# Score products on 64 rows of the array, in pairs of banks

## The diff under test

The four heads' queries are stored like the keys, two heads one above the other, without zero rows. A head's scores are a matmul on its own 64 rows, written to a bank of its own: two heads fill banks 0 and 1, or 2 and 3, in turn. A second semaphore tells that the second bank is full, and VectorE reads both banks in one instruction. A query chain is evicted by one instruction of 128 partitions instead of two of 64. Dense chains and value products share banks 4 to 7 in turn. In the score tile the order of head and key block is exchanged for two-block tiles. The diff, with "..." between its parts:

```diff
 LAG = 2
 
 ALLB = (0, 1, 2, 3, 4, 5, 6, 7)
-DENSEB = (5, 6, 7)
-SB = (0, 1, 2)
-PVB = (3, 4)
+BESIDEB = (4, 5, 6, 7)
+SB = (0, 2)
 
 
 W_ORDER = (["k2", "q2", "v2", "k1", "v1", "q1", "k0", "v0", "q0", "pz0", "pz1", "po0", "po1",
...
             for key, first, _ in PIECES[gi][slot]:
                 if first == 0:
                     n += 1
-                    B.take(key, DENSEB, "act" if n % 2 else "dve")
+                    B.take(key, BESIDEB, "act" if n % 2 else "dve")
             if slot < len(TILES[gi]):
                 B.take(("s", gi, slot), SB, "dve")
             for u in units_in(gi, slot):
                 for key in out_tiles(gi, u):
-                    B.take(key, PVB, "act" if gi == 2 else "dve")
+                    B.take(key, BESIDEB, "act" if gi == 2 else "dve")
     for j in range(8):
         for T in range(4):
             if j == 0:
...
     es = ExitStack()
     with es:
         arena = es.enter_context(nc.sbuf_tensor("arena", [128, ARENA_KB * 256], F32))
-        psf = [es.enter_context(nc.psum_tensor("psf%d" % i, [128, 512], F32)) for i in range(8)]
+        psum = es.enter_context(nc.psum_tensor("psum", [128, 8 * 512], F32))
+        psf = [psum[:, i * 512:(i + 1) * 512] for i in range(8)]
 
         def V(off_kb, nbytes, dt=F32, pat=None, **kw):
             off = int(off_kb * KB)
...
 
         q_at, k_at, v_at = {2: 56, 1: 128, 0: 56}, {2: 72, 1: 180, 0: 72}, {2: 88, 1: 190, 0: 80.5}
         n_blk = {gi: (blocks(gi) + 1) * DIL[gi] for gi in (2, 1, 0)}
-        Qz = {gi: V(q_at[gi], 16 * KB, BF16, "p (h t) -> p h t", h=4) for gi in q_at}
+        Q2 = {gi: V(q_at[gi], 8 * KB, BF16, "p (c t) -> p c t", c=2) for gi in q_at}
         KT = {gi: V(k_at[gi], 512 * n_blk[gi], BF16, "p (c b t) -> p c b t", c=2, t=128) for gi in k_at}
         Vb = {gi: V(v_at[gi], 768 * n_blk[gi], BF16, "p (b n) -> p b n", n=384) for gi in v_at}
         V_COL = (0, 64, 192, 256)
...
         btab_in = {gi: sem("btab_in%d" % gi) for gi in (2, 1, 0)}
         ptab_in, grp_in, wat_in, wo_in = sem("ptab_in"), sem("grp_in"), sem("wat_in"), sem("wo_in")
         gmlp_in, gfin_in = sem("gmlp_in"), sem("gfin_in")
-        eps_set, ones_set, zero_set = sem("eps_set"), sem("ones_set"), sem("zero_set")
+        eps_set, ones_set = sem("eps_set"), sem("ones_set")
+        second_full = [sem("second_full%d" % i) for i in range(2)]
         squared, logged, rstd_done, xn_done, uthl_done = sem("squared"), sem("logged"), sem("rstd_done"), sem("xn_done"), sem("uthl_done")
         pt_done, ln_done, rcp_done, at_done = sem("pt_done"), sem("ln_done"), sem("rcp_done"), sem("at_done")
         merged_done, hb_done, squared2, ms_done, r2_done = sem("merged_done"), sem("hb_done"), sem("squared2"), sem("ms_done"), sem("r2_done")
...
                 last[b] = max(n, last.get(b, 0))
             for b, n in sorted(last.items()):
                 e.wait_ge(ps_done[b], n)
+
+        def scores_full(e, key):
+
+            b, _ = at[key]
+            full(e, key)
+            e.wait_ge(second_full[b // 2], score_turn[key])
+            return psum[:, b * 512:(b + 2) * 512].rearrange("p (h n) -> p h n", h=2)
+
+        score_turn = {}
+        for key in at:
+            if key[0] == "s":
+                score_turn[key] = 1 + sum(at[k][0] == at[key][0] for k in score_turn)
 
         def claim(e, key):
             b, n = at[key]
...
 
             for gi in (2, 1, 0):
                 d, nb = DIL[gi], blocks(gi)
-                Q, K, Vg = Qz[gi], KT[gi], Vb[gi]
+                Q, K, Vg = Q2[gi], KT[gi], Vb[gi]
                 t0 = first_tile[gi]
 
-                def key_block(c, r, j):
-                    return K[:, c, r * (nb + 1) + j, :]
+                def key_block(hh, c, r, j):
+                    return K[64 * hh:64 * hh + 64, c, r * (nb + 1) + j, :]
 
                 for slot in range(SLOTS[gi]):
                     for key, first, end in PIECES[gi][slot]:
...
                         r, p, js = TILES[gi][slot]
                         if slot == 0:
                             emptied(pe, group_chains(gi))
-                            pe.wait_ge(zero_set, 4 if gi == 2 else 8)
+                            if gi == 2:
+                                emptied(pe, [k for k in INPUT if at[k][0] in (1, 3)])
                         key = ("s", gi, slot)
-                        ps = claim(pe, key)
+                        first_bank = at[key][0]
+                        claim(pe, key)
                         qb = r * nb * 128
                         if len(js) == 2:
-                            for i, (j, m) in enumerate(((nb, nb), (0, 1))):
-                                inst = pe.matmul(ps[:, i * 256:(i + 1) * 256], lhsT=key_block(p, r, j),
-                                                 rhs=Q[:, 2 * p:2 * p + 2, qb + (m - 1) * 128:qb + m * 128], start=True, stop=True)
+                            cuts = ((nb, nb, nb), (0, 1, 1))
                         else:
-                            j = js[0]
-                            lo, hi = max(j, 1), min(j + 1, nb)
-                            n = 256 * (hi - lo + 1)
-                            inst = pe.matmul(ps[:, 0:n], lhsT=key_block(p, r, j),
-                                             rhs=Q[:, 2 * p:2 * p + 2, qb + (lo - 1) * 128:qb + hi * 128], start=True, stop=True)
-                        inst.then_inc(ps_full[at[key][0]], 1)
+                            cuts = ((js[0], max(js[0], 1), min(js[0] + 1, nb)),)
+                        o = 0
+                        for j, lo, hi in cuts:
+                            n = 128 * (hi - lo + 1)
+                            for hh in range(2):
+                                inst = pe.matmul(psf[first_bank + hh][:, o:o + n], lhsT=key_block(hh, p, r, j),
+                                                 rhs=Q[64 * hh:64 * hh + 64, p, qb + (lo - 1) * 128:qb + hi * 128], start=True, stop=True)
+                                if j == cuts[-1][0]:
+                                    inst.then_inc(ps_full[first_bank] if hh == 0 else second_full[first_bank // 2], 1)
+                            o += n
                     for u in units_in(gi, slot):
                         last = [t for t, uu in UNITS[gi] if uu == u][0]
                         if u == 0:
...
                                 pT = pTl[(t0 + 2 * u + h // 2) % NPT]
                                 for i, j in enumerate((1, 0)):
                                     inst = pe.matmul(ps[:, h * 128:(h + 1) * 128], lhsT=Vg[:, j * 16 + u, V_COL[h]:V_COL[h] + 128],
-                                                     rhs=pT[:, i * 256 + (h % 2) * 128:i * 256 + (h % 2) * 128 + 128],
+                                                     rhs=pT[:, (h % 2) * 256 + i * 128:(h % 2) * 256 + i * 128 + 128],
                                                      start=i == 0, stop=i == 1)
                             inst.then_inc(ps_full[at[key][0]], 1)
                         elif gi == 1:
...
                                     if 0 < j < 4:
                                         o, q, n = (j - 1) * 128, hh * 256, 256
                                     elif j == 4:
-                                        o, q, n = 384, hh * 128, 128
+                                        o, q, n = 384, hh * 256, 128
                                     else:
-                                        o, q, n = 0, 256 + hh * 128, 128
+                                        o, q, n = 0, hh * 256 + 128, 128
                                     inst = pe.matmul(ps[:, o:o + n], lhsT=Vg[:, j * 4 + r, V_COL[h]:V_COL[h] + 128], rhs=pT[:, q:q + n],
                                                      start=j == 1, stop=j == 0, skip_group_check=True)
                                 inst.then_inc(ps_full[at[key][0]], 1)
...
                 inst.then_inc(ps_full[at[key][0]], 1)
 
             pe.wait_ge(ptab_in, 64)
+            emptied(pe, [("s", 0, n) for n in range(len(TILES[0]))])
             emptied(pe, [k for k in BESIDE[0] if k[0] == "pz"])
             pe.wait_ge(wat_in, 16)
             for j in range(8):
...
                 _, gi, c, T = key
                 d = DIL[gi]
                 n = 512 // d
-                out = []
-                for hh in range(2):
-                    rows = slice(64 * hh, 64 * hh + 64)
-                    dst = Qz[gi][rows, 2 * c + hh, :].rearrange("p (r i) -> p r i", r=d)[:, :, n * T:n * T + n]
-                    out.append((rows, dst, lambda ps: ps[:, 0:512].rearrange("p (i r) -> p r i", r=d)))
-                return out
+                dst = Q2[gi][:, c, :].rearrange("p (r i) -> p r i", r=d)[:, :, n * T:n * T + n]
+                return [(slice(0, 128), dst, lambda ps: ps[:, 0:512].rearrange("p (i r) -> p r i", r=d))]
             if kind == "v":
                 _, gi, n0, n1 = key
                 n = n1 - n0
...
                         if slot == 0:
                             dve.wait_ge(btab_in[gi], 16)
```

(25 more changed lines are left out.)

## The computation

```python
q, k, v, pz, ga, gp = jnp.split(rmsnorm(x) @ w_in, offs, axis=-1)
# per head group g: 4 heads of 64, dilation d in (1, 4, 16), blocks of 128 queries, 256 keys
s = einsum('znqhd,znkhd->znhqk', qb, kb) * (64 ** -0.5)
s = where(valid, s + bias, -inf)
o = einsum('znhqk,znkhd->znqhd', exp(s - logsumexp(s)), vb)
# the groups' outputs are then weighted by their denominators and merged
```

## The kernel as it stood

| What | Before |
|---|---|
| time, median of 3 runs (range) | 989.38 us (989.14 to 990.97) |
| profiled execution: time / span of the slowest core | 988.85 us / 986.9 us |
| spans of the eight cores | 985.6 to 986.9 us |
| granted TensorE clock | 0.998 to 0.999 of full speed |
| TensorE (PE) busy | 949.7 us, 96% |
| TensorE weight loads (PEld) busy | 503.7 us, 51% |
| VectorE (DVE) busy | 595.2 us, 60% |
| ScalarE (ACT) busy | 356.9 us, 36% |
| GpSimd (POOL) busy | 48.9 us, 5% |
| chain that ended last | PE 91%, ACT 3%, DMA 2%, issue 2%, DVE 2% |

### Its profile

One profiled execution on the slowest core, in us unless ns is written; L12 is line 12 of the kernel. 1 busy time (PEld: TensorE's weight loads), 2 busy tenths in 40 slices (PEclk: granted clock), 3 DMA queues, 4 the chain that ended last, 5 costly groups with the idle time before them and its releaser, 6 DMA issues.

```text
span 986.9 us, 16344 instructions; the slowest of 8 cores (985.6 to 986.9 us)
## 1 busy us (share of the span) xinstructions
PE 949.7 (96%) x5402; PEld 503.7 (51%) x5402; DVE 595.2 (60%) x824; ACT 356.9 (36%) x630; POOL 48.9 (5%) x67
## 2 busy tenths in 40 slices
PE   2899999999999999999999999999999999999997
PEld 1457877476776544444444444444444444444443
DVE  4795155687786443344477438475674848475587
ACT  4785177545776322222233330211102030201443
POOL 2211110102001000000000000000000000000000
PEclk9999999999999999999999999999999999999999
DMA  9973321303241950102394820504022050500034
GB/s 229 316 225 65 46 63 23 66 17 33 46 60 25 199 162 0 23 11 34 71 250 85 133 39 1 86 1 72 14 40 47 1 86 1 86 1 1 22 150 171
DMA packets 37823, 74.02 MB, mean 75 GB/s; under 512 B 22000, under 2 KB 22000, under 8 KB 35696
## 3 DMA queue, kind: packets, MB, share of 16 engines
q0 software_dynamic: 10368, 32.08, 21.3%
q1 hardware_dynamic: 27376, 40.90, 13.7%
HBM read 92.47 MB, written 8.39 MB: 102 GB/s over the span
## 4 chain that ended last, share of the span: by engine, by line
PE 91%; ACT 3%; DMA 2%; issue 2%; DVE 2%; SPq 0%; DVEq 0%; ACTq 0%; POOLq 0%
PE psf L436 67%; PE psf L480 8%; PE psf L484 6%; PE psf L491 3%; PE psf L562 1%; DMA arena<-xh 1%; DMA arena<-w_in 1%; PE psf L514 1%; PE psf L628 1%; ACT arena L759 1%; PE psf L556 1%; PE psf L576 1%; PE psf L594 1%; PE psf L611 1%; PE psf L505 1%
## 5 line engine op out<-in xcount | busy, mean ns | idle before, releaser
L436 PE MATMUL psf<-arena 128*128 128x512 bf16 x3072 | 663.7, 379 | 0.0
L436 PEld LDWEIGHTS psf<-arena 128*128 128x128 bf16 x3072 | 300.4, 98 | 361.5
L880 ACT ACTIVATE arena<-psf 128x512 f32<-128x512 f32 x128 | 76.4, 597 | 309.1 <-PE psf L436 309.1
L1084 DVE SCALAR_TENSOR_TENSOR arena<-psf,arena 128x512 f32<-128x512 f32 x224 | 166.9, 750 | 29.7 <-PE psf L436 10.9
L1072 DVE SCALAR_TENSOR_TENSOR arena<-psf,arena 128x512 bf16<-128x512 f32 x128 | 88.5, 692 | 135.4 <-ACT arena L880 135.4
L480 PE MATMUL psf<-arena 128*128 128x512 bf16 (+1 forms) x480 | 113.6, 378 | 5.3 <-DMA arena<-w_in 4.7
L1042 DVE TENSOR_TENSOR arena<-psf,arena 128x512 f32<-128x512 f32 x64 | 44.3, 692 | 96.6 <-PE psf L436 96.6
L865 ACT ACTIVATE arena<-psf 128x512 f32<-128x512 f32 x64 | 38.1, 597 | 118.4 <-PE psf L436 118.4
L836 ACT ACTIVATE arena<-arena 128x512 bf16<-128x512 f32 (+1 forms) x98 | 59.8, 618 | 29.5 <-DVE arena L1004 18.7
L480 PEld LDWEIGHTS psf<-arena 128*128 128x128 bf16 x480 | 45.2, 98 | 49.3 <-issue 7.8
L484 PE MATMUL psf<-arena 128*128 128x256 bf16 x552 | 65.9, 273 | 0.0
(11 more groups left out here) (74 smaller groups left out, 474.2 us busy)
## 6 DMA issues: line engine op xcount, KB each, us to landing
arena<-xh SPq DMA_DIRECT2D x48, 512.0 KB, 12.9
arena<-w_m POOLq DMA_DIRECT2D x16, 1024.0 KB, 13.4
arena<-w_in POOLq DMA_DIRECT2D x20, 512.0 KB, 10.2
y<-arena SPq DMA_DIRECT2D x15, 512.0 KB, 2.6
arena<-w_out POOLq DMA_DIRECT2D x1, 2048.0 KB, 19.4
arena<-btab SPq DMA_DIRECT2D x3, 512.0 KB, 3.9
arena<-w_po POOLq DMA_DIRECT2D x4, 384.0 KB, 6.7
arena<-gmix_b SPq DMA_DIRECT2D x1, 512.0 KB, 8.9
```

Source lines behind the costliest of these rows:

```text
L436: inst = pe.matmul(o, lhsT=l, rhs=r, start=i == 0, stop=i == len(pairs) - 1)
L880: act.activation(out=rtmp[no % 2], in_=w512(ps), func=AF.Relu).then_inc(relu_done, 1)
L1084: dve.scalar_tensor_tensor(out=hbuf[s][:, hs], in0=w512(full(dve, key)), scalar=r2[:, s:s + 1], in1=hbuf[s][:, hs], op0=ALU.mult, op1=ALU. ...
```

## Forecast, written ahead of the run

TensorE was taken to bound the kernel throughout (949.7 of 986.9 us busy). The sum 989.4 + 20.6 (shape visits) - 10.5 (overlap) - 2 (evictions) + 1 (banks) gave about 998 us; predicted 997 us, range 980 to 1011.

## Timing with the edit

New time over old: 1.0109, so slower.

The changed kernel takes 1000.73 us (median of 4 runs, the lowest 999.99) against 989.33 us before: a ratio of 1.0109, with a 95% interval of 1.0089 to 1.0129. It is slower by some 11 us. The profiled execution took 1001.02 us, with spans of 997.2 to 999.4 us on the eight cores at granted clocks of 0.996 to 0.999, so the clock plays no part.

The account below looks back on a forecast made before the run.

Parts of the forecast that it names:

- TensorE bounds the stage, so the array time of each score tile counts: Attention stages: score matmuls stand back to back with other TensorE work; score tiles occupy some 21 us of array time before.
- Two halves on different rows may run at the same time and save 10.5 us: Score matmuls: pairs on 64 rows with half the columns take 10.5 us if simultaneous; one after the other saves nothing.
- Each visit to another shape costs 0.21 us, 20.6 us for 98 tiles: Score tiles between full-width matmuls: changing the array's shape costs about 0.21 us in and out, 20.6 us for 98.
- The strongest way to the other side: Score tiles: a change of rows alone costs nothing and the halves overlap, about 978 us; chance 0.2.
- Net of the rows, therefore, about 10 us: Score tiles in the attention stages: 20.6 us added for visits, less 10.5 us saved by overlapping halves.
- Query evictions in one instruction give 2 us back in the input stage: Input stage, VectorE and ScalarE nearly full: one query eviction instruction instead of two gives an estimated 2 us back.
- Two score buffers and shared banks may cost 1 us: Bank plan: two score buffers instead of three, and shared banks, may add 1 us.
- its rival with a costly change of shape and no overlap: Score tiles: the shape switch costs time and the halves do not overlap, about 1008 us; no separate chance given.

## Looking back

### Why the prediction was right, and which term was mis-sized

The forecast was 997 us (980 to 1011), slower; the measured time is 1000.7 us, against 989.3 before. The loss has two causes of about one size: the scores' 64-row matmuls cost more array time than they save, since TensorE goes to the 64-row shape and back for each score tile, and dense chains (the projections computed beside the attention) now wait for banks that they share with value products (probabilities times values). With only the 64-row scores undone (128-row matmuls on zero-padded queries, new banks kept) the changed kernel took 995.4 us, so the rows account for 5.3 of the 11.4 us (1000.7 less 989.3). With only the sharing of four banks put into the kernel before, it took 994.6 us, 5.8 more. The attention stages alone, from the first score matmul to the first pooling matmul, give the same: 186.2 us before, 198.2 after (all cores but one), 192.5 with the rows undone and 192.0 with the sharing alone. The split is that of rows put on top of the new banks; 64-row scores with the old banks were not run.

- *TensorE bounds the stage, so the array time of each score tile counts.* Right. The attention stages grew from 186.4 to 198.2 us on the slowest core, the rest did not move.
- *Two halves on different rows may run at the same time and save 10.5 us.* Right. Two matmuls of 279 ns took 0.28 us together; with both heads put on the same 64 rows the kernel took 1009.5 us, 8.8 more.
- *Each visit to another shape costs 0.21 us, 20.6 us for 98 tiles.* Right, though read from products of 64 columns rather than 64 rows. In the traces a visit costs 0.09 to 0.11 us in and 0.10 to 0.11 us out. One extra 64-row matmul per tile in the kernel before made it 18.6 us slower; half as many visits in the changed kernel, with as many matmuls, made it 10.9 us faster, 0.22 us each. The strongest way to the other side, a change of rows that costs nothing, is thereby ruled out.
- *Net of the rows, therefore, about 10 us.* Right as array time: TensorE was busy 9.4 us longer in the attention stages (190.0 against 180.6). Too high as time of the kernel, since part of the cost fell where TensorE would have waited. Its waits were 11.7 us with the rows undone and are some 8 us with them; 2.3 us of the difference are waits for exponentials ahead of the value products of dilation 16. So 5.3 us remained.
- *Query evictions in one instruction give 2 us back in the input stage.* Wrong; at most 0.7 us came. That stage ended at 122.4 us on the slowest core, against 121.6, and in the mean of the eight cores at 120.9 against 121.6. The queries evicted there are all ScalarE's, and the fuller engine is VectorE. Between 50 and 75 us ScalarE fell from 22.00 to 18.28 us; VectorE was at 23.64 and is at 23.55, TensorE stayed at 22.98, and it waited 1.4 us for VectorE both times.
- *Two score buffers and shared banks may cost 1 us.* This is the step that failed in size: 5.8 us. Two score buffers in the kernel before cost nothing that shows (988.95 us); dense chains and value products sharing four banks cost it all (994.58 us). The forecast gave no working for its 1 us and did not follow the order of the banks. When two of four banks in turn go to value products, a dense chain comes back to the bank of the chain but one before it, not of the third before it. In the wait looked at, 1.47 us, that bank waited for VectorE behind two additions (1.28 us) and two quotients (1.39 us). In all, the waits ahead of dense chains grew from 1.4 to 7.4 us. Whether four banks in two separate sets would have cost as much was not run.

The errors nearly cancel: the rows were put 5 us too high (10.1 against 5.3), the banks 5 us too low (1 against 5.8), and the 2 us of the evictions hardly came. So it is partly luck that the forecast lies within 4 us of the measured time. Its terms add up to 998.5 us, and its rival with a costly change of shape and no overlap to 1009 us, not 1008.

### What to carry to other kernels

Price a change of the array's shape per visit, not per matmul: here some 0.2 us in and out, against 0.11 us that a pair of 256 columns saved, so one tile per visit loses, while issuing two tiles per visit brought the changed kernel from 1000.7 back to 989.8 us, about where it had started. When buffers of two kinds are put into one ring, follow the ring in order and ask whose eviction each claim waits for; five banks in two rings were here 5.8 us better than four in one. Before counting on work taken from an engine, look whether that engine ends the wait: 3.7 us less on ScalarE left TensorE where it was in a stretch where VectorE was busy 94% of the time.

### What the runs showed of the hardware

- Two 64-row matmuls on different halves of the array, writing to different banks, run at the same time (0.22 us from the pair's start to the next); on the same 64 rows they run one after the other although they write to different banks (0.32 us).
- At a change of rows the next weights are not loaded behind the running matmul (they started with the pair, at 264.93 and 264.94 us, and the load queue stood idle ahead of 97 of the 98 visits, 30.0 us in all). 0.09 to 0.11 us was lost on entering and 0.10 to 0.11 us on leaving, about what the narrow products of 64 columns had shown before (0.10 and 0.11 us). Whether the load or the emptying of the array sets that time was not told apart.
